# Sixteen experts in turn: silu, multiplication and turns two tiles earlier in the order of ScalarE and VectorE, the next expert's inputs two down tiles later

## The chip, the core and the metric

The kernel runs on one core of a Trainium2 chip. TensorE (PE) multiplies 128x128 stationary tiles with up to 512 moving columns into PSUM, ScalarE (ACT), VectorE (DVE) and GpSimd (POOL) work on what lies in SBUF, and SyncE (SP) issues most transfers from HBM. Every engine has its own stream of instructions, executes it in order, and waits on semaphores. The metric is the device time of one execution in microseconds; the lower, the better.

## The reference

Two transformer blocks in float32 over 1024 tokens of width 1024. The first ends in a mixture of 16 experts, in which each expert chooses its 128 tokens. The change touches only this part:

```
def moe_expert_choice(h, router_w, w_gate, w_up, w_down):
    cap = CAPACITY_FACTOR * T // N_EXPERTS              # 128 tokens
    aff = softmax(h @ router_w)
    gate, idx = top_k(swapaxes(aff, 1, 2), cap)
    xs = h[bidx, idx]                                   # 128 x 1024
    hid = silu(xs @ w_gate) * (xs @ w_up)               # 128 x 2048
    ye = (hid @ w_down) * gate[..., None]               # 128 x 1024
    return zeros_like(h).at[bidx, idx].add(ye)
```

An expert's three matrices are 1024x2048, 1024x2048 and 2048x1024 in float32: 25.2 MB an expert.

## The kernel before

**Tiles of weights.** `expert_weight` cuts each expert into 24 tiles of 1 MB: tiles 0 to 15 are gate and up, tiles 16 to 23 are down. Four columns blocks c = 0 to 3 of 512 hidden features take four tiles each: two of gate (4c, 4c+1), two of up (4c+2, 4c+3). SP loads tile n into one of eight staging places as soon as the tile eight before it has been cut (`sp_expert_weight`).

**Cutting.** A float32 product is made of three products of rounded parts. `act_expert_weight` (L1533) writes the rounded part of a tile, `expert_w_high`, on ScalarE; `low_expert_weight` (L1540) subtracts it from the tile on VectorE, or on GpSimd where n % 8 is 7 (tiles 7, 15 and 23 of every expert), and writes `expert_w_low`. There are four places for cut tiles, so ScalarE cuts tile n once TensorE has done tile n-4. Tile numbers run on from expert to expert: tile 24 below is the next expert's tile 0.

**TensorE** (`pe_experts`, products at L408). Each tile is 12 matmuls of 512 columns. The gate sums of block c lie in bank 2(c%2), the up sums in the bank behind it. After silu (ScalarE, L1637, `arena<-psum`) and the multiplication with the up sums (VectorE, L1680), the block's hidden values are turned by four 128x128 transposes (`pe_turn_hidden`, L421) into bank 4 + c%2, and cut again into `hidT_high` (ScalarE, L1643) and `hidT_low` (VectorE, L1684). Two down tiles use one block: down tiles 6 and 7 (tiles 22 and 23) need block 3. The down products sum up in banks 6 and 7.

**The next expert's inputs.** GpSimd gathers the tokens (L1735). In the middle of the down tiles TensorE turns them with eight transposes into banks 4 and 5 (`pe_inputs`), ScalarE and VectorE scale half each (L1651, L1694), ScalarE rounds (`xsT_high`, L1658) and VectorE subtracts (`xsT_low`, L1700, 128x1024). Both reads of L1700 and of L1540 are in SBUF; L1680 and L1684 read one operand from PSUM. After the last down tile VectorE scales the result (L1709), and GpSimd adds it to the tokens in HBM by an indirect transfer (L1740).

**What sets the order.** `expert_order` walks through one list of parts, and ScalarE, VectorE and GpSimd each take from it what concerns them. A `part("weight", x, n + CUTS)` stands where TensorE's tile n stands in its own code, so the list names the tile that is cut four tiles ahead.

Of the kernel before, what the change touches and what calls it, by code (L numbers as in the profile page):

```python
# [31 lines left out]
NE = 16  # L32
# [96 lines left out]
class Events:  # L129
# [16 lines left out]
    def at(self, name, *key):  # L146
        if self.counted:
            return self.values[name, key]
        return None, 0
# [254 lines left out]
def products(pe, out, pairs, first=True, last=True):  # L404

    for n, (a, b) in enumerate(pairs):
        for k, (x, y) in enumerate(((a.high, b.high), (a.low, b.high), (a.high, b.low))):
            mm = pe.e.matmul(out, x, y, start=(first and n == 0 and k == 0),  # L408
                             stop=(last and n == len(pairs) - 1 and k == 2))
    return mm  # L410
# [8 lines left out]
def turns(pe, m, outs_ins):  # L419
    for out, in_ in outs_ins:  # L420
        tr = pe.e.transpose(out, in_, m.ident[0:in_.shape[0], 0:in_.shape[0]])  # L421
    return tr
# [1079 lines left out]
def low_lane(n):  # L1502

    return "pool" if n % 8 == 7 else "dve"
# [9 lines left out]
def experts_gone(m, lane):  # L1514
    for name in ("pe", "act", "dve"):
        lane.wait_ge(*m.at("end", "route", name))
    lane.wait_ge(*m.at("x_stored_0", TT - 2))
    lane.wait_ge(*m.at("x_stored_1", TT - 1))
    lane.wait_ge(*m.at("xn_stored", TT - 1))
# [9 lines left out]
def act_expert_weight(m, act, n):  # L1529
    if n >= CUTS:  # L1530
        act.wait_ge(*m.at("expert_mm", n - CUTS))
    act.wait_ge(*m.at(f"expert_in_{n % 8}", n))
    act.e.activation(m.expert_w[n % CUTS].high, m.staged[n % 8], ACT.Copy).then_inc(*act.done("expert_high", n))  # L1533
# [10 lines left out]
def expert_order(part):  # L1544

    for x in range(NE):
        for c in range(FF // BANK):
            for n in range(2):
                for r in range(2):
                    part("weight", x, 4 * c + 2 * n + r + CUTS)  # L1550
            part("hidden", x, c)
            if c:
                part("turn", x, c - 1)
        for c in range(8):
            if c == 2:
                if x + 1 < NE:
                    part("inputs", x + 1, 0)
                if x + 2 < NE:
                    part("gather", x + 2, 0)
            if c == 3 and x + 1 < NE:  # L1560
                part("inputs_low", x + 1, 0)
            if c == 4:
                part("turn", x, 3)
            part("weight", x, 16 + c + CUTS)
        part("out", x, 0)


def pe_inputs(m, pe, x):
    i = x % 2
    pe.claim(4, 2)  # L1570
    pe.wait_ge(*m.at(f"gathered_{i}", x))
    turns(pe, m, [(m.bank(4, D)[:, j * P:(j + 1) * P], m.xs[i][:, j * P:(j + 1) * P]) for j in range(DT)]
          ).then_inc(*pe.done("inputs_turned", x))
    pe.hold(4, 1, "inputs_act", x, DT // 2 - 1)
    pe.hold(5, 1, "inputs_dve", x, DT - 1)


def pe_turn_hidden(m, pe, x, c):
    b = 4 + c % 2
    pe.claim(b)  # L1580
    pe.wait_ge(*m.at("hidden", x, c))
    turns(pe, m, [(m.bank(b)[:, k * P:(k + 1) * P], m.hid[:, (4 * c + k) * P:(4 * c + k + 1) * P]) for k in range(4)]
          ).then_inc(*pe.done("hidden_turned", x, c))
    pe.hold(b, 1, "hidden_low", x, c)


def pe_experts(m, pe):
    at = m.at
    pe_inputs(m, pe, 0)
    for x in range(NE):  # L1590
        i = x % 2
        for c in range(FF // BANK):
            for n in range(2):
                b = 2 * (c % 2) + n
                pe.claim(b)
                for r in range(2):
                    t = EXPERT_TILES * x + 4 * c + 2 * n + r
                    w = m.expert_w[t % CUTS].rearrange("p (k n) -> p k n", k=4)
                    pe.wait_ge(*at(f"expert_low_{low_lane(t)}", t))
                    pe.wait_ge(*at("inputs_low", x))  # L1600
                    products(pe, m.bank(b), [(m.xsT[i][:, 4 * r + k, :], w[:, k, :]) for k in range(4)],
                             first=(r == 0), last=(r == 1)).then_inc(*pe.done("expert_mm", t))
                pe.hold(b, 1, "hidden" if n else "hidden_gate", x, c)
            if c:
                pe_turn_hidden(m, pe, x, c - 1)
        pe.claim(6, 2)
        for c in range(8):
            if c == 2 and x + 1 < NE:
                pe_inputs(m, pe, x + 1)
            if c == 4:  # L1610
                pe_turn_hidden(m, pe, x, 3)
            t = EXPERT_TILES * x + 16 + c
            w = m.expert_w[t % CUTS].rearrange("p (k n) -> p k n", k=2)
            pe.wait_ge(*at(f"expert_low_{low_lane(t)}", t))
            pe.wait_ge(*at("hidden_low", x, c // 2))
            for half in range(2):
                mm = products(pe, m.bank(6 + half), [(m.hidT[:, 2 * c + k, :], w[:, k, half * BANK:(half + 1) * BANK])
                                                     for k in range(2)], first=(c == 0), last=(c == 7))
            mm.then_inc(*pe.done("expert_mm", t))
        pe.hold(6, 2, "expert_out", x, 1)  # L1620
    pe.end("experts")


def act_experts(m, act):
    at = m.at
    last = NE * EXPERT_TILES

    def part(kind, x, c):
        i = x % 2
        if kind == "weight" and EXPERT_TILES * x + c < last:  # L1630
            act_expert_weight(m, act, EXPERT_TILES * x + c)
        if kind == "hidden":
            b = 2 * (c % 2)
            if x:
                act.wait_ge(*at("hidden_turned", x - 1, 3))
            act.wait_ge(*at("expert_mm", EXPERT_TILES * x + 4 * c + 1))
            act.e.activation(m.hid[:, c * BANK:(c + 1) * BANK], m.bank(b), ACT.Silu  # L1637
                             ).then_inc(*act.done("hidden_gate", x, c))
        if kind == "turn":
            act.wait_ge(*at("hidden_turned", x, c))  # L1640
            if x:
                act.wait_ge(*at("expert_mm", EXPERT_TILES * x - 1))
            act.e.activation(m.hidT.high[:, 4 * c:4 * c + 4, :],  # L1643
                             m.bank(4 + c % 2).rearrange("p (k c) -> p k c", k=4), ACT.Copy
                             ).then_inc(*act.done("hidden_high", x, c))
        if kind == "inputs":
            act.wait_ge(*at("inputs_turned", x))
            if x:
                act.wait_ge(*at("inputs_low", x - 1))
            for j in range(DT // 2):  # L1650
                act.e.activation(m.xsF[:, j, :], m.bank(4)[:, j * P:(j + 1) * P], ACT.Identity,  # L1651
                                 bias=m.ffn_shift[:, j:j + 1], scale=m.ffn_scale[:, j:j + 1]
                                 ).then_inc(*act.done("inputs_act", x, j))
            act.wait_ge(*at("inputs_dve", x, DT - 1))
            act.wait_ge(*act.turn)
            if x >= 2:
                act.wait_ge(*at("expert_mm", EXPERT_TILES * (x - 2) + 15))
            act.e.activation(m.xsT[i].high, m.xsF, ACT.Copy).then_inc(*act.done("inputs_high", x))  # L1658

    experts_gone(m, act)  # L1660
    for n in range(CUTS):
        act_expert_weight(m, act, n)
    part("inputs", 0, 0)
    expert_order(part)
    act.end("experts")


def dve_experts(m, dve):
# [47 lines left out]
    part("inputs", 0, 0)  # L1716
    part("inputs_low", 0, 0)
    expert_order(part)
    dve.end("experts")

# [991 lines left out]
def tensor_program(m, pe):  # L2712
    pe_start(m, pe)
    pe_values(m, pe)
    pe_hgrn(m, pe)
    pe_sgu(m, pe)
    pe_gates(m, pe)
    pe_merge(m, pe)
    pe_out(m, pe)
    pe_route(m, pe)  # L2720
    pe_experts(m, pe)
    pe_second(m, pe)
    pe_heads(m, pe)
    pe_lru(m, pe)
    pe_attention(m, pe)
    pe_second_out(m, pe)
    pe_ffn(m, pe)
# [115 lines left out]
```

## Time and profile before

| what | value |
|---|---|
| median of 3 runs | 4033.1 us (4031.71 to 4033.74) |
| the profiled execution's own time | 4028.88 us |
| its span, first to last instruction | 4027.6 us |
| TensorE matmul busy | 3595.7 us, 89% of the span |
| VectorE busy | 2135.8 us, 53% |
| ScalarE busy | 1563.4 us, 39% |
| GpSimd busy | 504.2 us, 13% |
| mean granted TensorE clock | 0.945 |
| HBM read / written | 539.81 MB / 25.17 MB |

The experts run from about 1322 us to 2520 us of the span. The page's forty slices show this stretch by its transfers: the GB/s row is at 303 to 361 there, and the share of the 16 DMA engines at 8 or 9 tenths, where it is 0 to 5 tenths outside. The chain that ended last is TensorE for 77% of the span and VectorE for 11%; the line that it names most is L408, the products of cut parts, with 53%. The busy share of TensorE counts overlapping matmuls and is no measure of how far it is from its peak.

### The profile page before, as it was taken

What the parts mean: (1) busy time and instruction counts of PE and PEld (TensorE: products, weight loads), DVE (VectorE), ACT (ScalarE), POOL (GpSimd) and SP (SyncE); (2) the same over time, 40 slices, a digit from 0 to 9 for tenths busy, and PEclk for the clock granted to TensorE, in tenths of its full rate; (3) what the DMA queues carried; (4) which work ended last, traced back from release to release, by engine and by line L of the source; (5) the groups of instructions that cost most, each with busy time, mean ns of one, the idle gap of its engine ahead of it and who ended that gap; (6) DMA issues with size and microseconds to landing.
All of it is one profiled execution on the core that took longest, in us unless ns stands there. A gap on an engine that the chain in (4) does not pass through costs nothing.

```text
span 4027.6 us, 38229 instructions
## 1 busy us (share of the span) xinstructions
PE 3595.7 (89%) x16034; PEld 2718.8 (68%) x16034; DVE 2135.8 (53%) x2211; ACT 1563.4 (39%) x1553; POOL 504.2 (13%) x278
## 2 busy tenths in 40 slices
PE   6999889999994899999999999488698999999997
PEld 2466664368841677777777777465487787787786
DVE  1055552231224788888888888456885343232332
ACT  2011102231101677677677676326674222131221
POOL 0020110000000222222222222002200010000010
PEclk8999999999997899999999999799899999999999
DMA  5100003112041899999999998300101111111111
GB/s 199 48 22 11 16 6 133 50 33 94 27 152 63 313 355 358 333 357 357 334 358 356 334 361 303 121 21 6 42 1 42 32 52 48 42 47 47 48 47 63
DMA packets 316171, 567.46 MB, mean 141 GB/s; under 512 B 14828, under 2 KB 115168, under 8 KB 316000
## 3 DMA queue, kind: packets, MB, share of 16 engines
q1 hardware_dynamic: 311392, 548.24, 38.0%
q0 software_dynamic: 4608, 16.78, 1.6%
q8 instruction: 127, 2.08, 0.2%
q14 instruction: 44, 0.36, 0.0%
HBM read 539.81 MB, written 25.17 MB: 140 GB/s over the span
## 4 chain that ended last, share of the span: by engine, by line
PE 77%; DVE 11%; ACT 7%; issue 3%; DMA 1%; SPq 0%; POOL 0%; ACTq 0%; DVEq 0%
PE psum L408 53%; PE psum L415 8%; PE psum L658 7%; PE psum L816 3%; PE psum L421 2%; DVE xsT_low L1700 2%; ACT expert_w_high L1533 1%; DVE small L2365 1%; PE psum L2235 1%; ACT arena L2315 1%; DVE probT_low L2373 1%; ACT probT_high L2324 1%; DVE arena L1694 1%; DVE arena L978 0%; PE psum L857 0%
## 5 line engine op out<-in xcount | busy, mean ns | idle before, releaser
L1540 DVE TENSOR_TENSOR expert_w_low<-arena,expert_w_high 128x2048 fp32r<-128x2048 f32 x336 | 808.2, 2433 | 163.9 <-ACT expert_w_high L1533 160.0
L1533 ACT ACTIVATE expert_w_high<-arena 128x2048 fp32r<-128x2048 f32 x384 | 732.8, 1917 | 374.5 <-PE psum L408 332.9
L408 PE MATMUL psum<-expert_w_high,xsT_high 128*128 128x512 f32 x1024 | 402.3, 393 | 7.6 <-DVE xsT_low L1700 7.6
L408 PE MATMUL psum<-expert_w_low,xsT_high 128*128 128x512 f32 x1024 | 399.4, 390 | 0.0
L408 PE MATMUL psum<-expert_w_high,xsT_low 128*128 128x512 f32 x1024 | 399.1, 390 | 0.0
L2594 DVE TENSOR_TENSOR ffn_w_low<-arena,ffn_w_high 128x1024 fp32r<-128x1024 f32 x72 | 88.3, 1226 | 531.8 <-ACT ffn_w_high L2588 531.8
L408 PE MATMUL psum<-h3T_high,ffn_w_high 128*128 128x512 f32 x768 | 301.0, 392 | 13.6 <-DVE arena L2693 7.3
L1540 POOL TENSOR_TENSOR expert_w_low<-arena,expert_w_high 128x2048 fp32r<-128x2048 f32 x48 | 225.5, 4697 | 651.3 <-ACT expert_w_high L1533 651.3
L408 PE MATMUL psum<-h3T_high,ffn_w_low 128*128 128x512 f32 x768 | 300.6, 391 | 0.0
L408 PE MATMUL psum<-h3T_low,ffn_w_high 128*128 128x512 f32 x768 | 300.4, 391 | 0.0
L421 PE MATMUL psum<-ident,arena 128*128 128x128 f32 (+2 forms) x1328 | 191.5, 284 | 121.9 <-DVE arena L1460 37.7
L658 PE MATMUL psum<-arena 128*128 128x512 f32 x640 | 290.4, 597 | 2.3 <-ACT arena L726 2.3
L408 PE MATMUL psum<-expert_w_high,hidT_high 128*128 128x512 f32 x512 | 218.8, 427 | 71.3 <-DVE hidT_low L1684 71.3
L421 PEld LDWEIGHTS psum<-ident,arena 128*128 128x128 f32 (+2 forms) x1328 | 156.6, 147 | 175.7 <-DVE arena L1460 38.2
L2588 ACT ACTIVATE ffn_w_high<-arena 128x1024 fp32r<-128x1024 f32 x72 | 76.4, 1061 | 455.5 <-PE psum L408 452.4
L415 PE MATMUL psum<-arena 128*128 128x512 f32 x544 | 236.0, 594 | 5.4 <-DVE arena L1258 3.1
L408 PEld LDWEIGHTS psum<-expert_w_high,xsT_high 128*128 128x128 f32 x1024 | 192.7, 188 | 46.9 <-issue 7.9
L408 PEld LDWEIGHTS psum<-expert_w_low,xsT_high 128*128 128x128 f32 x1024 | 192.5, 188 | 40.5
L408 PEld LDWEIGHTS psum<-expert_w_high,xsT_low 128*128 128x128 f32 x1024 | 192.7, 188 | 39.3
L408 PE MATMUL psum<-expert_w_low,hidT_high 128*128 128x512 f32 x512 | 211.1, 412 | 0.0
L408 PE MATMUL psum<-expert_w_high,hidT_low 128*128 128x512 f32 x512 | 210.9, 412 | 0.0
L658 PEld LDWEIGHTS psum<-arena 128*128 128x128 f32 x640 | 116.8, 193 | 120.4 <-issue 120.4
(335 smaller groups left out, 6319.2 us busy)
## 6 DMA issues: line engine op xcount, KB each, us to landing
arena<-in_expert_w_gate SPq DMA_DIRECT2D x128, 1024.0 KB, 8.1
arena<-in_expert_w_up SPq DMA_DIRECT2D x128, 1024.0 KB, 6.7
arena<-in_expert_w_down SPq DMA_DIRECT2D x128, 1024.0 KB, 8.6
arena<-in_ada_w SPq DMA_DIRECT2D x12, 2048.0 KB, 10.3
arena<-in_w_up SPq DMA_DIRECT2D x48, 512.0 KB, 3.7
arena<-in_w_in SPq DMA_DIRECT2D x44, 512.0 KB, 3.8
arena<-in_w_down SPq DMA_DIRECT2D x24, 512.0 KB, 3.7
arena<-in_x SPq DMA_DIRECT2D x4, 1024.0 KB, 16.0
```

Source lines behind the costliest of these rows:

```text
L408: mm = pe.e.matmul(out, x, y, start=(first and n == 0 and k == 0), stop=(last and n == len(pairs) - 1 and k == 2))
L415: mm = pe.e.matmul(out, a, b, start=(n == 0), stop=(n == len(pairs) - 1))
L421: tr = pe.e.transpose(out, in_, m.ident[0:in_.shape[0], 0:in_.shape[0]])
L658: mm = pe.e.matmul(m.bank(b), w[:, k, :], m.hT[:, k, half * BANK:(half + 1) * BANK], start=(k == 0), stop=(k == DT - 1))
L816: mm = pe.e.matmul(m.bank(b, T)[:, chunk(c)], m.key[d][:, chunk(c)], rhs[:, chunk(c)], start=True, stop=True)
L1533: act.e.activation(m.expert_w[n % CUTS].high, m.staged[n % 8], ACT.Copy).then_inc(*act.done("expert_high", n))
L1540: lane.e.tensor_tensor(m.expert_w[n % CUTS].low, m.staged[n % 8], m.expert_w[n % CUTS].high.bitcast(F32), ALU.subtract).then_inc(*lane.don ...
L1694: dve.e.tensor_scalar(m.xsF[:, j, :], m.bank(5)[:, (j - 4) * P:(j - 3) * P], m.ffn_scale[:, j:j + 1], m.ffn_shift[:, j:j + 1], ALU.mult, A ...
L1700: dve.e.tensor_tensor(m.xsT[i].low, m.xsF, m.xsT[i].high.bitcast(F32), ALU.subtract).then_inc(*dve.done("inputs_low", x))
L2235: mm = pe.e.matmul(m.bank(2 * z + half), q[rows, t * P:(t + 1) * P], key[rows, keys], start=(k == 0), stop=(k == 2))
L2588: act.e.activation(m.ffn_w[n % 2].high, m.ffn_slots[n % 3], ACT.Copy).then_inc(*act.done("ffn_w_high", n))
L2594: dve.e.tensor_tensor(m.ffn_w[n % 2].low, m.ffn_slots[n % 3], m.ffn_w[n % 2].high.bitcast(F32), ALU.subtract).then_inc(*dve.done("ffn_w_lo ...
```

## The change

In `expert_order`, the silu of block c (part "gate") is taken out of "hidden" and stands ahead of the cut of tile 4c+5, the multiplication ("hidden") ahead of the cut of tile 4c+7; before, both stood behind that of tile 4c+7. The turn of block c-1 stands behind block c's gate tiles instead of behind its up tiles, on TensorE too. The turn of block 3 moves from down tile 4 to down tile 2, the next expert's inputs and the gather for the expert after it from down tile 2 to down tile 4, and the subtraction `xsT_low` from down tile 3 to down tile 5. ScalarE's silu of block c waits until the expert before has turned its block c, where it waited for block 3.

```
         for c in range(FF // BANK):
             for n in range(2):
                 for r in range(2):
+                    if r:
+                        part("hidden" if n else "gate", x, c)
                     part("weight", x, 4 * c + 2 * n + r + CUTS)
-            part("hidden", x, c)
-            if c:
-                part("turn", x, c - 1)
+                if c and not n:
+                    part("turn", x, c - 1)
         for c in range(8):
             if c == 2:
+                part("turn", x, 3)
+            if c == 4:
                 if x + 1 < NE:
                     part("inputs", x + 1, 0)
                 if x + 2 < NE:
                     part("gather", x + 2, 0)
-            if c == 3 and x + 1 < NE:
+            if c == 5 and x + 1 < NE:
                 part("inputs_low", x + 1, 0)
-            if c == 4:
-                part("turn", x, 3)
             part("weight", x, 16 + c + CUTS)
         part("out", x, 0)
...
                 pe.hold(b, 1, "hidden" if n else "hidden_gate", x, c)
-            if c:
-                pe_turn_hidden(m, pe, x, c - 1)
+                if c and not n:
+                    pe_turn_hidden(m, pe, x, c - 1)
         pe.claim(6, 2)
         for c in range(8):
-            if c == 2 and x + 1 < NE:
+            if c == 2:
+                pe_turn_hidden(m, pe, x, 3)
+            if c == 4 and x + 1 < NE:
                 pe_inputs(m, pe, x + 1)
-            if c == 4:
-                pe_turn_hidden(m, pe, x, 3)
...
-        if kind == "hidden":
+        if kind == "gate":
             b = 2 * (c % 2)
             if x:
-                act.wait_ge(*at("hidden_turned", x - 1, 3))
+                act.wait_ge(*at("hidden_turned", x - 1, c))
```

The order on VectorE from block 3's multiplication to the end of an expert's down tiles, before:

```order
L1680 TENSOR_TENSOR arena<-arena,psum 128x512
L1684 TENSOR_TENSOR hidT_low<-psum,hidT_high 128x512
L1540 TENSOR_TENSOR expert_w_low<-arena,expert_w_high 128x2048 x2
L1694 TENSOR_SCALAR arena<-psum,small,mod 128x128 x4
L1540 TENSOR_TENSOR expert_w_low<-arena,expert_w_high 128x2048
L1700 TENSOR_TENSOR xsT_low<-arena,xsT_high 128x1024
L1684 TENSOR_TENSOR hidT_low<-psum,hidT_high 128x512
L1540 TENSOR_TENSOR expert_w_low<-arena,expert_w_high 128x2048 x4
```

And on VectorE in the same stretch now (line numbers behind `expert_order` are one higher):

```order
L1681 TENSOR_TENSOR arena<-arena,psum 128x512
L1540 TENSOR_TENSOR expert_w_low<-arena,expert_w_high 128x2048 x3
L1685 TENSOR_TENSOR hidT_low<-psum,hidT_high 128x512
L1540 TENSOR_TENSOR expert_w_low<-arena,expert_w_high 128x2048
L1695 TENSOR_SCALAR arena<-psum,small,mod 128x128 x4
L1540 TENSOR_TENSOR expert_w_low<-arena,expert_w_high 128x2048
L1701 TENSOR_TENSOR xsT_low<-arena,xsT_high 128x1024
L1540 TENSOR_TENSOR expert_w_low<-arena,expert_w_high 128x2048 x3
```

The last `hidT_low` of an expert, block 3's, stood behind `xsT_low`; it now stands ahead of it, of the scaling of the inputs and of the subtractions of tiles 22 and 24 (23 is GpSimd's).

The order on ScalarE from the last cut before block 0's silu to block 1's hidden values, before:

```order
L1533 ACTIVATE expert_w_high<-arena 128x2048 x8
L1637 ACTIVATE arena<-psum 128x512
L1533 ACTIVATE expert_w_high<-arena 128x2048 x4
L1637 ACTIVATE arena<-psum 128x512
L1643 ACTIVATE hidT_high<-psum 128x512
L1533 ACTIVATE expert_w_high<-arena 128x2048 x4
```

And on ScalarE now:

```order
L1533 ACTIVATE expert_w_high<-arena 128x2048 x5
L1638 ACTIVATE arena<-psum 128x512
L1533 ACTIVATE expert_w_high<-arena 128x2048 x4
L1638 ACTIVATE arena<-psum 128x512
L1533 ACTIVATE expert_w_high<-arena 128x2048
L1644 ACTIVATE hidT_high<-psum 128x512
L1533 ACTIVATE expert_w_high<-arena 128x2048 x3
```

Each silu has moved ahead of three cuts, and the rounding of a turned block has one cut between itself and the silu of the next block.

## Rows read from the trace of the kernel before

**Rows 1.** Waits of TensorE in the experts: total us, times, longest us

```profile
PE psum L408 <- DVE hidT_low L1684: 71.3, 15, 4.8
```

**Rows 2.** Timeline of TensorE, one expert: start us, us, [idle before]

```profile
1700.48 0.39 PE L408 MATMUL psum<-expert_w_high,xsT_high 128*128 128x512 f32 x1
...
1762.93 0.39 PE L408 MATMUL psum<-expert_w_low,hidT_high 128*128 128x512 f32 x1
1768.07 0.77 PE L408 MATMUL psum<-expert_w_high,hidT_high 128*128 128x512 f32 x1 [4.75 <-DVE hidT_low L1684]
...
1772.41 0.40 PE L408 MATMUL psum<-expert_w_high,hidT_low 128*128 128x512 f32 x1
...
1775.62 0.39 PE L408 MATMUL psum<-expert_w_high,xsT_high 128*128 128x512 f32 x1
```

**Rows 3.** Chain of waits up to that matmul: start us, us, what

```profile
1761.74 5.58 DVE xsT_low L1700
1767.32 0.61 DVE hidT_low L1684
```

**Rows 4.** Timeline of GpSimd, the same place

```profile
1761.39 4.85 POOL L1540 TENSOR_TENSOR expert_w_low<-arena,expert_w_high 128x2048 fp32r<-128x2048 f32 x1 [17.96 <-ACT expert_w_high L1533]
```

**Rows 5.** Instructions of the subtractions: count, duration ns min/median/max, first and last start

```profile
L1700 DVE TENSOR_TENSOR xsT_low<-arena,xsT_high x16: 1226/5582/5587, 1320.9 to 2437.7; 128x1024 fp32r<-128x1024 f32 x16
...
L1540 DVE TENSOR_TENSOR expert_w_low<-arena,expert_w_high x336: 2274/2287/4117, 1309.6 to 2506.8; 128x2048 fp32r<-128x2048 f32 x168
L1540 POOL TENSOR_TENSOR expert_w_low<-arena,expert_w_high x48: 4602/4635/4861, 1336.9 to 2509.6; 128x2048 fp32r<-128x2048 f32 x48
```

**Rows 6.** Timeline of ScalarE: cuts, a silu, the inputs' scaling and rounding

```profile
1700.68 1.92 ACT L1533 ACTIVATE expert_w_high<-arena 128x2048 fp32r<-128x2048 f32 x1 [0.80 <-PE psum L408]
1703.40 1.92 ACT L1533 ACTIVATE expert_w_high<-arena 128x2048 fp32r<-128x2048 f32 x1 [0.80 <-PE psum L408]
...
1735.62 0.58 ACT L1637 ACTIVATE arena<-psum 128x512 f32<-128x512 f32 x1
...
1752.90 1.49 ACT L1651 ACTIVATE arena<-psum,mod,small 128x128 f32<-128x128 f32 x4
1756.63 1.06 ACT L1658 ACTIVATE xsT_high<-arena 128x1024 fp32r<-128x1024 f32 x1 [2.24 <-DVE arena L1694]
```

**Rows 7.** Stretches of 5 us: busy by engine, then clock, DMA share, GB/s

```profile
1705.00:1710.00 5.00, 5.00 (x23) 4.13 (x22) 5.00 (x4) 3.40 (x3) 3.37 (x1) 1.00 1.04 345
1710.00:1715.00 5.00, 5.00 (x24) 4.14 (x23) 3.63 (x3) 3.88 (x4) 1.44 (x1) 1.00 0.97 272
1715.00:1720.00 5.00, 5.00 (x24) 4.14 (x23) 3.77 (x1) 3.40 (x3) 3.18 (x1) 1.00 1.03 356
...
1730.00:1735.00 5.00, 5.00 (x26) 4.14 (x25) 4.58 (x3) 3.40 (x3) 0.00 (x0) 1.00 1.02 409
...
1740.00:1745.00 5.00, 5.00 (x24) 4.09 (x23) 5.00 (x3) 3.56 (x2) 3.29 (x2) 1.00 1.01 367
1745.00:1750.00 5.00, 5.00 (x26) 4.19 (x25) 4.85 (x4) 4.53 (x4) 0.00 (x0) 1.00 1.01 359
1750.00:1755.00 5.00, 5.00 (x28) 4.22 (x27) 4.78 (x4) 3.59 (x6) 0.00 (x0) 1.00 1.05 396
1755.00:1760.00 5.00, 5.00 (x26) 4.12 (x25) 2.07 (x6) 3.37 (x3) 0.00 (x0) 1.00 1.05 385
...
1765.00:1770.00 5.00, 1.93 (x5) 1.58 (x6) 5.00 (x3) 0.39 (x1) 1.24 (x1) 0.55 0.81 251
...
sum 75.00, PE 70.25 PEld 57.73 DVE 63.21 ACT 51.94 POOL 20.34; mean PE 4.68 PEld 3.85 DVE 4.21 ACT 3.46 POOL 1.36
```

**Rows 8.** Transfers from 1300 to 2540 us: packets, MB, share of 16 engines; median landing

```profile
q1 hardware_dynamic: 169448, 402.73, 88.0%
q0 software_dynamic: 4608, 16.78, 5.4%
...
arena<-in_expert_w_down SPq DMA_DIRECT2D x128, 1024.0 KB, 8.6
```

## The prediction

> **What bounds the kernel now.** I read the waits of TensorE in the stretch of the experts first, since the page's chain puts most of the span on its products. In this stretch TensorE waits in one place that repeats: 15 times, 71.3 us in all, for `hidT_low` [rows 1]. The timeline shows one of them [rows 2]: expert after expert starts 75.14 us apart (1700.48 to 1775.62); the last matmul of down tile 5 starts at 1762.93, the first of down tile 6 only at 1768.07, and those behind it come at about half the pace. In the stretch with the wait the granted clock is 0.55, a mix of the two levels 2.4 and 1.2 GHz, where it is 1.00 in the stretches around [rows 7]; from 1772.41 on the pace is back.
>
> The chain behind this wait [rows 3] goes back through `hidT_low` of block 3 (0.61 us) to `xsT_low`, which took 5.58 us. This is odd for 128x1024, half of a weight tile, which takes 2.29 us; its shortest execution took 1.23 us [rows 5]. The reason stands in GpSimd's row: the subtraction of tile 23 ran there from 1761.39 for 4.85 us [rows 4], and `xsT_low`, begun at 1761.74, ended 1.1 us behind it. VectorE's L1540 shows the same stretching (2.29 median, 4.12 at most [rows 5]). So an expert loses its time because block 3's `hidT_low` stands in line behind an instruction that GpSimd holds up.
>
> **What the wait is worth.** A tile is 12 matmuls in 2.72 us, as the cuts that follow TensorE show (1700.68, 1703.40 [rows 6]): 0.227 us a matmul. The gap is 1768.07 - 1762.93 - 0.23 = 4.91 us. The ten matmuls from 1768.07 to 1772.41 take 4.34 us instead of 2.27, so the lower clock costs 2.07 us more. Together 6.98 us an expert: without it an expert is 75.14 - 6.98 = 68.2 us of TensorE, and 15 experts save 104.7 us.
>
> **The change, part by part.** No instruction, byte or transfer is added or taken away; only places in line change. In the following, a tile's regular path is: ScalarE starts its cut 0.2 us behind the end of the tile four before it (1700.48 and 1700.68 [rows 2, 6]), 1.92 us, then VectorE 2.29 us: ready 4.4 us behind that end. TensorE wants it three tiles or 8.16 us behind that end: 3.7 us to spare.
>
> *Silu earlier* (0.58 us [rows 6]): the cut of tile 4c+5 stands behind it, 3.1 us to spare. *Multiplication earlier*: it waits for the same tile as ScalarE's cut of tile 4c+7, so VectorE does it while that cut runs; its 0.6 us (as `hidT_low`, same width [rows 3]) is inside the spare time too. I cost both at 0, and at 0.6 us a block if VectorE has no spare time. It has: 63.21 of 75 us busy, the stretched instructions included [rows 7], so 59 of 68.2 once `xsT_low` is 4.35 us shorter. *Turns of blocks 0 to 2* come two tiles sooner: the multiplication of block c-1 stands behind a subtraction that is ready 4.4 us behind the end of the block's third tile, so it ends 4.4 - 2.7 + 0.6 = 2.3 us behind its last up tile; TensorE comes to the turn after two more tiles, 5.4 us. Cost 0.
>
> *Block 3's turn at down tile 2.* Count from the end of tile 17. TensorE turns at once. ScalarE is in the cut of tile 21 until 2.1, then rounds the block (as wide as a silu) by 2.7; VectorE subtracts tile 21 until 4.4, then the block until 5.0. TensorE needs it for tile 22, four tiles or 10.9 us away. It was 4.75 us late and is 5.9 us early. `hidT_low` reads PSUM and one operand in SBUF.
>
> *Inputs at down tile 4.* TensorE's eight transposes write banks 4 and 5, so they now wait for `hidT_low` of block 3 (5.0), and TensorE comes there after two tiles, 5.4 or a little later by the turn. This is the wait that the change adds and its tightest place: 0.4 us. Behind it stand down tile 4 and all that follows. Count from the end of tile 19: GpSimd subtracts tile 23 from 2.2 to 6.9. ScalarE cuts tile 23 until 2.1, scales the inputs (1.49 us) and rounds them (1.06 us [rows 6]) until 4.7, and cuts tile 24 until 6.6; VectorE's subtraction of tile 24 is held up until 6.9 and ends at 9.1, `xsT_low`, at its own 1.23 us, at 10.3. TensorE wants both after four tiles, 10.9 us, plus eight transposes: 0.6 us or more to spare. *The gather* now stands behind GpSimd's tile 23 instead of ahead of it, about 5 us later; it serves the expert after next, a whole expert away. SP's queue keeps its order and its waits. So on the engines nothing is late next, and the new limit must be looked for in the transfers.
>
> **The transfers.** Expert weights are 25.17 MB, gather and scatter 0.52 MB each: 26.2 MB in 68.2 us would be 384 GB/s. Rows 7 show what the queue can do when it is full: 409 GB/s on down tiles, 396 and 385 on gate and up tiles, which I take as 390. That is 8.39/0.409 = 20.5 us and 16.78/0.390 = 43.0 us. In the three stretches with the scatter (345, 272, 356) 4.87 MB moved where 390 GB/s would be 5.85, which is 2.5 us lost, and 1.3 us for its own bytes; in the two with the gather (367, 359) 0.7 us lost and 1.3 us. Sum 20.5 + 43.0 + 3.8 + 2.0 = 69.3 us an expert. This is 1.1 us above TensorE's 68.2, so the staged tiles slowly run out. They hold a reserve: tile n is asked for when tile n-8 has been subtracted (4.4 us behind the end of tile n-12) and wanted 0.2 us behind the end of tile n-4, 8 x 2.72 - 4.2 = 17.5 us later; it lands after 8.6 us [rows 8], so about 9 us are in hand. Over 15 experts 15 x 1.1 - 9 = 8 us come back as waits. I add 2 us for the clock that such waits may cost, by the size above.
>
> **Sum.** 104.7 - 10 = 95 us, from the profiled execution's own time of 4028.9 us: 3934 us. The median of the runs stands 4.2 us above it, so I predict 4033.1 - 95 = 3938 us.
>
> **Bounds.** Below: if the transfers keep up with TensorE, 104.7 us, 3928 us, and 2 us lower for the spread of the runs. Above: the queues' packets took 93.4% of 16 engines over 1240 us [rows 8], 1158 us or 72.4 us an expert. If this busy time could not be packed more tightly, 15 x (72.4 - 68.2) - 9 = 54 us come back: a gain of 51 us, 3982 us. Rows 7 have shares up to 1.05, at which the same packets would take 69.0 us; I stay with 69.3.
>
> The Trainium skill (HBM Reference, the capacity and bandwidth table) gives a core about 358 GB/s as its share, and adds that a core streaming alone measures well above it. By the share 26.2 MB would be an estimated 73.2 us an expert, 15 x 5.0 - 9 = 66 us come back, and the time 3994 us; the trace's 409 and 396 GB/s [rows 7] agree with the second statement and not with the first, so I give the share 2 in 100, inside rival (2).
>
> **Rivals.** (1) *TensorE alone is the bound*, 3928 us: for it, that the lost bandwidth around the scatter was read where SP itself issued slowly, so the queue may not have been full; against it, the gate and up rate. 20 in 100. (2) *The transfers are the bound from the first experts*, because the busy time of the queues is fixed by what they carry: 72.4 us an expert, 3982 us by the bound above. For it, the shares near 1.0 in stretches of 345 and 359 GB/s; against it, 409 at nearly the same share. 13 in 100. (3) *The wait moves instead of going*: block 3's `hidT_low` gets behind a subtraction that GpSimd holds up, and TensorE waits at the transposes of the inputs. The hold-up is at most 4.6 us, less the 0.4 to spare: 4.2 us of gap and 2.1 us of clock, 6.3 of the 6.98 us; 4022 us. Against it: GpSimd's tile 15 is done and tile 23 not cut when it is due. 5 in 100. (4) *Slower*: late transfers break TensorE's stream in several places of an expert, and each break drops the clock. With a break of 1.1 us and 2.07 us of clock each, three breaks an expert cost 9.5 us, more than the 6.98 saved: 15 x 2.5 = 38 us more, 4071 us; it turns slower from the third break on. Against it: a slower TensorE asks for tiles more slowly, and the breaks end. 3 in 100. The forecast keeps 59 in 100.
>
> What counts as no change is 0.2% or 8 us, about what a measurement of this kernel can tell. Cases of the forecast, (1) and (2) are faster, and of (3) nearly all: 95 in 100; 2 for the same, 3 for slower. The range of 8 in 10 is 3926 to 3982 us: from TensorE's floor to the upper bound of the transfers.
>
> **What would show it.** In the profile after, TensorE's waits for `hidT_low` at the down products are gone, expert after expert starts 68 to 70 us apart, `xsT_low` has a median near 1.23 us, and the subtraction of tile 24 is stretched a little. The mean granted clock rises by about the 15 drops of 4.3 us. If the transfers bind, the cuts on ScalarE wait for DMA landings in the later experts and not in the first ones, and the GB/s of the stage is about 380. It would be wrong if TensorE waited at the inputs' transposes for `hidT_low`, or if the experts were more than 71 us apart from the start.

## The result, and the profile after

The changed kernel takes 3925.78 us (median of four runs, 3922.28 to 3926.66) where the kernel before takes 4033.12 us: a ratio of 0.9733, 95% interval 0.9716 to 0.975, 107.3 us less. The forecast was 3938 us with a range of 3926 to 3982. The direction and the source of the gain were right; the gain is 12 us larger than forecast, and the time lies 0.2 us below the range.

The waits of TensorE from 1290 to 2440 us, in total us, times, longest us. The row of [rows 1] has no successor: the 15 waits for `hidT_low` are gone, and what is left are single waits at the start of the experts.

```profile
PE psum L421 <- DVE arena L1460: 37.7, 1, 37.7
PE psum L408 <- DVE xsT_low L1701: 7.4, 1, 7.4
PE psum L421 <- DMA arena<-x_normed,arena: 6.9, 1, 6.9
```

TensorE's timeline over one expert, against [rows 2]. The first gate matmul of one expert and of the next are 68.10 us apart, where they were 75.14; the first matmul of down tile 6 (1658.89) follows its neighbour by 0.22 us.

```profile
1596.23 0.39 PE L408 MATMUL psum<-expert_w_high,xsT_high 128*128 128x512 f32 x1
...
1658.67 0.39 PE L408 MATMUL psum<-expert_w_low,hidT_high 128*128 128x512 f32 x1
1658.89 0.39 PE L408 MATMUL psum<-expert_w_high,hidT_high 128*128 128x512 f32 x1
...
1664.33 0.39 PE L408 MATMUL psum<-expert_w_high,xsT_high 128*128 128x512 f32 x1
```

The subtractions of the inputs, against [rows 5]: the median of `xsT_low` is 1.21 us instead of 5.58, so GpSimd holds it up in no expert.

```profile
L1701 DVE TENSOR_TENSOR xsT_low<-arena,xsT_high x16: 1209/1211/1226, 1320.3 to 2342.7; 128x1024 fp32r<-128x1024 f32 x16
```

Stretches of 100 us in the middle of the experts (busy by engine, then granted clock, DMA share, GB/s), before and after. The clock is 1.00 throughout where it was 0.97, and the transfers move 387 GB/s.

```profile
1700.00:1800.00 100.00, 95.25 (x425) 78.45 (x424) 85.13 (x48) 70.21 (x49) 28.32 (x7) 0.97 0.97 343
```

```profile
1700.00:1800.00 100.00, 100.00 (x462) 82.94 (x461) 86.82 (x55) 77.29 (x57) 37.06 (x8) 1.00 1.04 387
```

What ScalarE waits for from 1330 to 2400 us, and SP's queue. No cut waits for a transfer: each waits 0.8 us at most for TensorE, and SP still waits 714 us for VectorE to subtract tiles before it may load. So TensorE is the bound in the steady experts, from the second (starts 68.11 to 68.14 us apart) to the last, and the transfers are not.

```profile
ACT expert_w_high L1533 <- PE psum L408: 195.3, 283, 0.8
```

```profile
SPq L1511 <- DVE expert_w_low L1540: 713.6, 332, 12.6
```

### The profile page after: what moved, and what is told of

The parts are those of the page before. It is cut to its first block and busy times, and to the rows that moved or that the text cites. A ratio compares the mean times of both kernels' runs of the same rounds, so it can differ in the third digit from the quotient of the medians.

```text
span 3920.8 us, 38165 instructions
## 1 busy us (share of the span) xinstructions
PE 3559.0 (91%) x16034; PEld 2693.8 (69%) x16034; DVE 2092.7 (53%) x2211; ACT 1569.1 (40%) x1553; POOL 571.4 (15%) x278
## 5 line engine op out<-in xcount | busy, mean ns | idle before, releaser
L1540 DVE TENSOR_TENSOR expert_w_low<-arena,expert_w_high 128x2048 fp32r<-128x2048 f32 x336 | 836.8, 2526 | 132.0 <-ACT expert_w_high L1533 131.8
L1540 POOL TENSOR_TENSOR expert_w_low<-arena,expert_w_high 128x2048 fp32r<-128x2048 f32 x48 | 233.5, 4865 | 581.9 <-ACT expert_w_high L1533 581.9
L2707 POOL TENSOR_TENSOR actT_low<-arena,actT_high 128x1024 fp32r<-128x1024 f32 x24 | 57.5, 2396 | 1000.5 <-ACT actT_high L2633 1000.5
L408 PE MATMUL psum<-expert_w_high,hidT_high 128*128 128x512 f32 x512 | 202.2, 395 | 0.0
L408 PE MATMUL psum<-expert_w_low,hidT_high 128*128 128x512 f32 x512 | 199.7, 390 | 0.0
```

What stands on the lines that cost most here:

```text
L1540: lane.e.tensor_tensor(m.expert_w[n % CUTS].low, m.staged[n % 8], m.expert_w[n % CUTS].high.bitcast(F32), ALU.subtract).then_inc(*lane.don ...
L2707: pool.e.tensor_tensor(m.actT[f].low, m.conv[up_number(g, f, 1) % 3], m.actT[f].high.bitcast(F32), ALU.subtract).then_inc(*pool.done("act_ ...
```

## The experiments

**e1: only the down tiles in the new order.** The kernel before, with these lines alone of the change (and the same on TensorE):

```
         for c in range(8):
             if c == 2:
+                part("turn", x, 3)
+            if c == 4:
...
-            if c == 3 and x + 1 < NE:
+            if c == 5 and x + 1 < NE:
                 part("inputs_low", x + 1, 0)
-            if c == 4:
-                part("turn", x, 3)
```

Expected: 

> Only the order of the down tiles is changed (block 3's turn at down tile 2, inputs at 4, xsT_low at 5); silu, multiplication and the turns of blocks 0 to 2 stay where they were before. Theory (the whole gain is block 3's hidT_low getting out from behind xsT_low): the multiplication of block 3 then ends 5.0 us behind the end of tile 15 and TensorE comes to its turn after two tiles, 5.4 us, so nothing waits or 0.5 us an expert do: 3926 to 3933 us. Rival (silu and multiplication have to be early as well, or block 3 is late at its turn): 1 us or more of wait at the turn in each expert, 3940 us and above.

Measured: 3928.28 us (3927.74 to 3929.47), ratio 0.9743 (0.9726 to 0.9759). The down tiles alone bring 104 of the 107 us. The experts are 68.19 to 68.28 us apart instead of 68.11 to 68.14, 2 us in 15; TensorE has no row of waits in the steady experts.

**e2: only silu, multiplication and turns of blocks 0 to 2 in the new order.** The changed kernel with the down tiles put back (on TensorE too):

```
         for c in range(8):
             if c == 2:
-                part("turn", x, 3)
-            if c == 4:
...
-            if c == 5 and x + 1 < NE:
+            if c == 3 and x + 1 < NE:
                 part("inputs_low", x + 1, 0)
+            if c == 4:
+                part("turn", x, 3)
```

Expected: 

> Only silu, multiplication and the turns of blocks 0 to 2 are moved; the down tiles keep the order of before. Theory: the 4.8 us wait at down tile 6 stays with its clock drop, 4033 us, within 0.2%. Rival (the earlier silu gives part of the gain): several us an expert less, 4000 us or below.

Measured: 4030.95 us (4025.85 to 4035.86), ratio 0.9995 (0.9985 to 1.0005): no change. Its waits of TensorE have the row of before, hardly altered:

```profile
PE psum L408 <- DVE hidT_low L1685: 71.4, 15, 4.8
```

So the earlier silu, multiplication and turns of blocks 0 to 2 bring nothing by themselves, and about 2 us on top of the new order of the down tiles (e1); that order brings the rest. It consists of three moves, of block 3's turn, of the inputs with their gather, and of `xsT_low`, and no run takes them one by one.

**e3: the kernel before without GpSimd's share of the subtractions.**

```
-    return "pool" if n % 8 == 7 else "dve"
+    return "dve"
```

Expected: 

> The kernel before, with every subtraction of a weight tile on VectorE and none on GpSimd. Theory (GpSimd's tile 23 holds up xsT_low): xsT_low takes 1.2 us in every expert instead of 5.6, tile 23's 2.2 us now stand between it and hidT_low, so the wait at down tile 6 falls from 4.75 to about 2.6 us and the experts from 75.1 to about 73 us: 4033 - 15 x 2.1 = 4001 us, and 3970 if a wait of 2.6 us leaves the clock up. Rival (something else stretches xsT_low): it stays at 5.6 us, tile 23 adds 2.2 us to the wait, 4066 us.

Measured: 3982.8 us (3981.06 to 3984.06), ratio 0.9878 (0.9862 to 0.9895). VectorE has 48 subtractions more, and the kernel is 50 us faster. `xsT_low` takes its own time, and the wait of TensorE (second fence) falls to 2.6 us:

```profile
L1700 DVE TENSOR_TENSOR xsT_low<-arena,xsT_high x16: 1217/1219/1226, 1325.0 to 2394.7; 128x1024 fp32r<-128x1024 f32 x16
```

```profile
PE psum L408 <- DVE hidT_low L1684: 38.9, 15, 2.6
```

That settles the cause of the 5.58 us: it was GpSimd's subtraction beside it. The wait fits a plain line of instructions: 4.75 us, less the 4.36 by which `xsT_low` is shorter, plus 2.2 for tile 23, is 2.6. By the same sum, moving only `xsT_low` away from GpSimd's subtraction, with block 3's turn where it was, would leave an estimated wait of 0.4 us; no run tries this. The time lies between the two sizes expected, 4001 and 3970, since the clock dropped behind 9 of the 15 waits (below). The Trainium skill (SBUF — State Buffer, "SBUF: two separate sides") says that VectorE's instructions with two operands in SBUF and GpSimd's share one pair of ports as an exclusive lock for a whole instruction; this and [rows 3, 4] agree.

**e4: the transfers alone.** TensorE leaves out a third of the experts' products (both of their calls pass `three=2`), and the subtractions do half of the columns; every transfer stays.

```
-        for k, (x, y) in enumerate(((a.high, b.high), (a.low, b.high), (a.high, b.low))):
+        for k, (x, y) in enumerate(((a.high, b.high), (a.low, b.high), (a.high, b.low))[:three]):
...
+                             first=(r == 0), last=(r == 1), three=2).then_inc(*pe.done("expert_mm", t))
...
+        half = slice(0, 1024)
+        lane.e.tensor_tensor(m.expert_w[n % CUTS].low[:, half], m.staged[n % 8][:, half],
+                             m.expert_w[n % CUTS].high[:, half].bitcast(F32), ALU.subtract
...
```

Expected: 

> The changed kernel with less arithmetic in the experts, so that the transfers alone bind: TensorE leaves out the product with expert_w_low (8 of 24 matmuls of a pair of tiles), and the subtractions do half the columns. All transfers stay. TensorE then needs about 46 us an expert, ScalarE about 52. Prediction's term: transfers need 69.3 us an expert, experts 69 to 70 us apart. Theory now (they needed less than TensorE's 68.1): 67 to 68 us, from 2.70 us a gate or up tile, 2.56 a down tile, 1.4 for the gather and 2.4 for the scatter, 67.5. Rival (they had much in hand): 64 us or below. By the queues' packet time of before: 72 us.

Measured: 3896.67 us (two runs, 3895.61 and 3897.72), ratio 0.9664 (0.9644 to 0.9683). Now ScalarE's cuts wait for transfers, in every kind of tile:

```profile
ACT expert_w_high L1533 <- DMA arena<-in_expert_w_gate: 79.8, 87, 3.2
ACT expert_w_high L1533 <- DMA arena<-in_expert_w_up: 70.8, 69, 2.1
ACT expert_w_high L1533 <- DMA arena<-in_expert_w_down: 54.7, 103, 1.2
ACT expert_w_high L1533 <- PE psum L408: 23.6, 41, 0.9
```

The transfers from 1700 to 2380 us (packets, MB, mean), then four stretches of 5 us: gate and up tiles, down tiles, and two with the scatter in them:

```profile
DMA packets 110074, 264.06 MB, mean 388 GB/s; under 512 B 4176, under 2 KB 4424, under 8 KB 110047
```

```profile
1605.00:1610.00 5.00, 4.52 (x22) 3.51 (x21) 2.45 (x2) 3.98 (x4) 0.00 (x0) 1.00 1.05 387
1620.00:1625.00 5.00, 4.73 (x20) 3.30 (x18) 2.93 (x4) 4.14 (x4) 0.00 (x0) 1.00 1.02 409
1655.00:1660.00 5.00, 3.22 (x15) 2.04 (x14) 3.05 (x3) 3.40 (x3) 0.18 (x1) 1.00 1.09 355
1660.00:1665.00 5.00, 4.28 (x20) 3.06 (x19) 0.00 (x0) 1.84 (x2) 2.37 (x1) 1.00 1.03 342
```

At a full queue, gathers and scatters included, 26.2 MB take 26.2/0.388 = 67.5 us; from the second on, the experts are 66.7 to 68.5 us apart, 67.7 in the mean. That is 0.4 to 0.6 us below TensorE's 68.1, and not 69.3. Against 390 GB/s the two stretches with the scatter lose (35 + 48) x 5 us = 0.42 MB or 1.1 us; with 1.3 us for the scatter's own bytes 2.4 us, where the prediction had 3.8.

**e5: 1 MB more an expert.** The changed kernel, with two loads into a free place:

```
     for n in range(8, NE * EXPERT_TILES + 3):
         sp_expert_weight(m, sp, n)
+        x, at = divmod(n, EXPERT_TILES)
+        if x < NE and at in (10, 22):
...
+            sp.e.dma_start(spare, feature_tile(w[0:2 * P, :], 0, BANK)).then_inc(*sp.landing("spare_in", spare_n))
```

Expected: 

> The changed kernel with 1 MB more loaded in each expert (two loads of 512 KB into a free place, behind tiles 10 and 22; nothing reads them), so that the transfers need about 67.6 + 2.7 = 70.3 us an expert, 2.2 us more than TensorE. Theory (TensorE binds in the changed kernel, transfers half a us below it, about 9 us of staged tiles in hand): the first four experts stay 68.1 us apart, the later ones go to 70.3, and 15 x 2.2 - 9 = 24 us come on top: 3950 us, 3945 to 3956. Rival (transfers have several us an expert in hand): 3926 us, no change. Rival (the prediction's 69.3 us were right and only hidden): 72 us an expert from the start, 15 x 3.9 = 58 us, 3984 us.

Measured: 3950.74 us (3949.86 to 3952.28), ratio 0.9798 (0.9782 to 0.9815), 25 us above the changed kernel where 24 were expected. From the second expert on, the starts are 68.11, 68.14, 68.11 and 68.82 us apart, the later ones 70.1 to 71.5, 70.5 in the mean. That is again the rate of e4, with no arithmetic left out: 27.3 MB at 388 GB/s are 70.3 us. Where the lateness arrives at TensorE, two waits show: at the tiles that GpSimd subtracts, and at the inputs' transposes.

```profile
PE psum L408 <- POOL expert_w_low L1549: 9.3, 10, 1.1
...
PE psum L421 <- DVE hidT_low L1694: 6.6, 11, 0.6
```

So both sizes hold: the transfers were half a us from binding, and the staged tiles hold about 9 us.

**e6: the inputs one down tile sooner.**

```
-            if c == 4:
+            if c == 3:
                 if x + 1 < NE:
                     part("inputs", x + 1, 0)
...
-            if c == 5 and x + 1 < NE:
+            if c == 4 and x + 1 < NE:
                 part("inputs_low", x + 1, 0)
```

Expected: 

> The changed kernel with the inputs (and the gather) at down tile 3 instead of 4 and xsT_low at 4 instead of 5. Theory (the wait that the change adds is at the inputs' transposes, for block 3's hidT_low): TensorE comes there 2.7 us sooner and waits about 2 us in each expert; the clock stays up behind a gap of 2 us: 15 x 2 = 30 us more, 3956 us; with a drop behind each gap 3977 us. Rival (block 3's hidT_low is ready far earlier than reckoned): 3926 us, no change.

Measured: 3965.85 us (3963.58 to 3968.77), ratio 0.9833 (0.9816 to 0.9849), between the two sizes, since the clock dropped behind 5 of the 15 waits (last section). The wait is where it was looked for, 2.05 us in the mean:

```profile
PE psum L421 <- DVE hidT_low L1685: 30.8, 15, 2.3
```

So the changed kernel has the inputs at the earliest down tile at which they don't cost anything.

**e7: the changed kernel without GpSimd's share.** The edit of e3 on the changed kernel.

Expected: 

> The changed kernel with all subtractions of weight tiles on VectorE, none on GpSimd. VectorE then has 24 x 2.2 + 8 = 61 us of work in 68.1. Theory (TensorE binds, and only the place of xsT_low gets tight, since tile 23's 2.2 us stand ahead of it): 0 to 0.5 us of wait an expert at the next expert's first tile, 3926 to 3934 us. Rival (VectorE needs GpSimd's help in the changed order): it falls behind, 70 us an expert or more, 3955 us and above.

Measured: 3931.57 us (3929.3 to 3935.39), ratio 0.9748 (0.9732 to 0.9764). The experts are 68.68 us apart, 0.56 more each, and the wait is at the next expert's first tile, for `xsT_low`. Of the row's 11.4 us, 7.2 are the first expert's, which the changed kernel has as well (7.4); at the other 15 the first matmul starts 0.65 to 0.68 us behind its neighbour instead of 0.23.

```profile
PE psum L408 <- DVE xsT_low L1701: 11.4, 16, 7.2
```

With the new order GpSimd's share of the subtractions (3 tiles of 24) is worth 6 us, little by the medians alone but plain in the spacing of the experts; in the old order it cost 50. No version that does all the work and is faster than the changed kernel came out of these runs: TensorE has no wait left in the steady experts, and the transfers stand half a us behind it.

## Why the prediction was right and where it was wrong

*The wait and its clock, 6.98 us in each of 15 experts, 104.7 us: right.* The last product of an expert's down tiles shows it (first and last start before and after; both begin at 1369.2 us):

```profile
L408 PE MATMUL psum<-expert_w_low,hidT_high x512: 388/389/628, 1369.2 to 2518.5; 128*128 128x512 f32 x171
```

```profile
L408 PE MATMUL psum<-expert_w_low,hidT_high x512: 388/389/398, 1369.2 to 2412.6; 128*128 128x512 f32 x171
```

105.9 us between 2518.5 and 2412.6, 1.2 more than worked out. That also leaves 1.4 of the 107.3 us for the rest of the program and the spread of the runs.

*The reason, `hidT_low` in line behind an instruction that GpSimd holds up: right*, by e3 (what holds up `xsT_low`, and how the line adds up) and by e1 and e2 (the order of the down tiles brings the gain).

*The edits costed at nothing: right.* TensorE has no row of waits in the steady experts. The place named as the tightest, the inputs' transposes with 0.4 us, is tight: block 3's `hidT_low` on VectorE (first fence) ends at 1583.67 and TensorE begins its eight transposes (second fence) at 1584.43; e6 moves it by one tile and pays 2 us an expert.

```profile
1583.00 0.67 DVE L1685 TENSOR_TENSOR hidT_low<-psum,hidT_high 128x512 fp32r<-128x512 f32 x1
```

```profile
1584.43 1.03 PE L421 MATMUL psum<-ident,arena 128*128 128x128 f32 x8
```

*The transfers, "Sum 20.5 + 43.0 + 3.8 + 2.0 = 69.3 us an expert": wrong, and the step that failed.* The measured sum is 67.5 us, 67.7 by the spacing of the experts (e4; e5 has the same rate with all the arithmetic in place). The rates of the weights were right. The term that was mis-sized is the scatter's: 3.8 us, where a full queue pays 2.4. What is left for the gather is 67.5 - 63.5 - 2.4 = 1.6 us, 1.8 by the spacing, little under the 2.0 forecast. The scatter's term was read as bandwidth lost in stretches of before [rows 7] in which TensorE's pace set how often SP issued, and the queue was not full: a down tile landed 8.6 us after its issue there [rows 8], 16.6 us in e4.

```profile
arena<-in_expert_w_down SPq DMA_DIRECT2D x80, 1024.0 KB, 16.6
```

Counted from issues and landings in the traces, 1.4 to 2.2 loads were under way in the 10 us behind a scatter's issue before, and 4.1 to 6.0 in e4 (means over 12 scatters). The sign of the comparison with 68.2 turned over: 1.1 us too many became 0.6 us to spare, and the 8 us of waits and 2 us of clock that I had come back did not come. These 10 us are most of the 12 between the gain forecast, 95, and the 107.3 measured; the 1.2 and the 1.4 above are the rest, less 0.3 of rounding. Why the share of the DMA engines stood near 1.0 in those stretches all the same is not settled.

*The rivals.* (1), TensorE alone, came true, with 3928 us for 3925.8; it had 20 in 100, and its reason, that the queue may not have been full around the scatter, is what e4 and the landing times bear out. I had that reason in hand and still gave the forecast 59. (2), 72.4 us by packet time, falls with e4: at a full queue shares are 1.03 to 1.09, so packet time is no measure of what a transfer needs. By the Trainium skill (HBM Reference, "Specifications (TRN2)") a core alone streams well above its share of 358 GB/s; 388 GB/s agree. (3) and (4) did not occur.

*The range.* Its lower end was TensorE's floor less 2 us. The floor itself was worked out from one expert, and an error of 0.08 us there is 1.2 us over 15. An end at a floor that may well be reached needs the floor's own error, here 1.2 + 1.4 = 2.6 us, and 2 were given.

*What I did not see:* GpSimd's scatter got slower and made a new tight place (last section). The subtraction of tile 24, which I expected to be stretched, takes its regular 2.29 us in the expert read; the one that is held up now, to 5.47 us at most, runs beside GpSimd's tile 7.

## To carry to other kernels

When an engine is stopped by something in another engine's line, look for what that line's instructions wait for and for what they share; here a new order of the down tiles, in which a 0.6 us instruction no longer stands behind a held-up one, was worth 104 us, and moving many that were not late about 2. Whether a transfer queue will bind after a speed-up can't be read from stretches in which the kernel itself paced it; use only stretches where the queue is full, or make a kernel in which nothing else can bind. And where two limits lie within 2% of each other, put the range around both.

## What the runs showed of the hardware

*The same wait dropped the clock in some experts and not in others.* In e3 the waits for block 3 are all 2.6 us long. Behind the first three the clock fell, and from then on behind every other one, 9 of 15. Behind one of them the matmuls keep their pace (first fence, steps of 0.31 and 0.23 us; the granted clock of 1752 to 1757 us is 1.00). Behind the next, six matmuls follow at steps of 0.56 and 0.43 us (second fence; the granted clock of 1824 to 1829 us is 0.66, a mix of 2.4 and 1.2 GHz). The expert with the drop is 1.4 us longer: 70.97 and 72.37 us in turn.

```profile
1754.48 0.47 PE L408 MATMUL psum<-expert_w_high,hidT_high 128*128 128x512 f32 x1 [2.62 <-DVE hidT_low L1684]
1754.79 0.40 PE L408 MATMUL psum<-expert_w_high,hidT_low 128*128 128x512 f32 x1
1755.02 0.39 PE L408 MATMUL psum<-expert_w_low,hidT_high 128*128 128x512 f32 x1
```

```profile
1825.47 0.77 PE L408 MATMUL psum<-expert_w_high,hidT_high 128*128 128x512 f32 x1 [2.58 <-DVE hidT_low L1684]
1826.03 0.63 PE L408 MATMUL psum<-expert_w_high,hidT_low 128*128 128x512 f32 x1
1826.46 0.63 PE L408 MATMUL psum<-expert_w_low,hidT_high 128*128 128x512 f32 x1
```

In e6, six waits of 1.8 us left the clock up, and behind five of the nine of 2.1 to 2.3 us it fell; the 1.1 us waits of e5 left it at 1.00 in the stretches of 100 us. A clock penalty has to be priced as a chance for gaps like these, not as a constant.

*GpSimd's issue of the scatter takes 7.78 us in the changed kernel where it took 3.37* (medians of 16, before and after):

```profile
L1740 POOL DMA_INDIRECT x_after_mixer<-arena x16: 1554/3372/3412, 1405.5 to 2520.6; - x16
```

```profile
L1741 POOL DMA_INDIRECT x_after_mixer<-arena x16: 1554/7780/7823, 1398.4 to 2414.7; - x16
```

The shortest, 1.55 us, is the last expert's, with no subtraction beside it. In the changed kernel it stands beside a run of three of VectorE's subtractions without a gap (first fence VectorE, second GpSimd). It ends at 1610.62, 1.46 us behind the end of the third, about its own time. Before, all but the last expert's ended 1.43 to 1.49 us behind the end of the first of two subtractions, though the second followed without a gap; in e5, where the median is 5.58 us, nine ended 1.45 or 1.46 us behind the second of three. So the issue takes its own time and that of one, two or three whole subtractions; what decides how many is not shown. GpSimd's tile 7 comes right behind it, ends at 1615.29, and TensorE takes that tile at 1615.76: half a us to spare, a place that the prediction did not have. In e1 TensorE comes to that tile earlier by a turn, and a step of 0.34 us there is part of its 0.1 us an expert.

```profile
1602.48 6.68 DVE L1540 TENSOR_TENSOR expert_w_low<-arena,expert_w_high 128x2048 fp32r<-128x2048 f32 x3
```

```profile
1602.84 7.78 POOL L1741 DMA_INDIRECT x_after_mixer<-arena  x1 [8.48 <-DVE arena L1710]
1610.08 5.21 POOL L1540 TENSOR_TENSOR expert_w_low<-arena,expert_w_high 128x2048 fp32r<-128x2048 f32 x1
```
